# Diagonals of a mixture-of-experts gather made on GpSimd, and a routing with fewer dependent steps

## The chip, the core and the metric

The kernel runs on one core of a Trainium2 chip. The metric is the device time of one execution in microseconds (us), lower is better. PE is TensorE, DVE is VectorE, ACT is ScalarE, POOL is GpSimd and SP is SyncE, which here only issues DMAs.

## The reference

The kernel is a chain of two transformer-like blocks. The part that the change touches is one layer of the first block, a product-key mixture of experts (PEER). For each of 512 tokens and each of 8 heads it scores two sets of 128 sub-keys, takes the best 16 of each, adds them pairwise to 256 candidates, takes the best 16 of these, and so has 128 picks per token out of 16384 experts:

```python
sub_s, sub_i = lax.top_k(s, K)                       # K = 16, of 128 keys, two sets a and b
cand = (sub_s[:, :, 0, :, None] + sub_s[:, :, 1, None, :]).reshape(T, PEER_HEADS, K * K)
top_s, top_i = lax.top_k(cand, K)
k1 = take_along_axis(sub_i[:, :, 0], top_i // K, axis=-1)
k2 = take_along_axis(sub_i[:, :, 1], top_i % K, axis=-1)
expert = k1 * PEER_N_KEYS + k2
g = softmax(top_s)
act = gelu(einsum('td,thkd->thk', hb, expert_u[expert])) * g
return einsum('thk,thkd->td', act, expert_v[expert])
```

Each expert has a row u and a row v of 1024 fp32 numbers, which lie behind each other in the kernel's table (8 KB).

## The kernel before, in words

`peer()` (L1606 to L2028) works on four tiles t of 128 tokens, the tokens on the partitions, and 128 picks i per tile: picks n = 128 t + i from 0 to 511. For each pick POOL issues one indirect gather (L1680) of 128 rows, 1 MB, into one of twelve slots. DVE multiplies the u half with the tokens and sums (dot, L1870; the profile shows a CUSTOM_DVE_ANT_0 and a DVE_READ_ACCUMULATOR2), ACT applies the gelu (`activate`, L1985), `weigh` (L1863, DVE) multiplies the identity with the activation and the softmax weight to a 128x128 diagonal, and PE multiplies the diagonal with the v half and adds into two banks (L1769, two matmuls of 128x512 in fp32). The diagonals lie in a ring of four in `evacuation_tmp`. PE's second matmul counts `used_slot`, and the gather of the pick that is next in the slot waits for it.

The first ten picks (EARLY) take another way: their v rows are weighed and summed on DVE (`sum_early`, L1876 to L1883) while PE still makes the queries and the scores of tile 0, and their slots lie in smaller free buffers. Between these, DVE also splits weights into two parts for PE (`low_piece`, L165).

Routing is cut into 16 units of two heads each, 32 picks. `route(m)` is a generator that DVE's loop drives with `advance(router, steps)`: up to the yield after which other work of the loop goes in between. A unit takes the top 16 with a maximum of eight, an index search and a replacement of these eight, and the same again. `key_digit` turns the index into the two key numbers by a comparison with 0 to 15, a product and a sum. Where instructions depend on each other on DVE, `dve.drain()` stands between them. In the main loop, DVE's order per pick n is dot(n), weigh(n-1), one step of `route` (two for n < 16), and at some picks the layer norm of the tile before. Unit m is routed two units ahead of its picks.

POOL's order is the gathers by n, with a few small norm operations between them. Each engine works its instructions off in the order of its program; engines wait for each other by semaphores.

Of the kernel before, what the change touches and what calls it, by code (L numbers as in the profile page):

```python
# [204 lines left out]
def advance(steps, number):  # L205

    for _ in range(number):
        next(steps, None)
# [1397 lines left out]
def peer(nc, core, d, mod):  # L1606
# [16 lines left out]
    with buffers(nc, qT=[P, PAIRS, SEQ], keysT=[P, PAIRS, PEER_KEYS], scores_even=[P, PAIRS, PEER_KEYS],  # L1623
                 expert=([P, NT, PICKS], U32), sub_s=[P, UNIT_PAIRS, K], sub_i=([P, UNIT_PAIRS, K], U32), sub_f=[P, UNIT_PAIRS, K],
                 top_i=([P, H, K], U32), digit=([P, Q], U32), digit_f=[P, Q], key_f=[P, 2, Q], steps=[P, K],
                 total=[P, H], gates=[P, 2, PEER_HEADS, K], score=[P, PICKS], weight=[P, PICKS]) as (
            qT, keysT, scores_even, expert, sub_s, sub_i, sub_f, top_i, digit, digit_f, key_f, steps, total, gates, score, weight):
        with stage(nc, "peer", "keys_loaded", "queried", "kept", "turned", "cast", "steps_ready", "evacuated", "projected", "key_scored", "copied", "read", "shifted",
# [16 lines left out]
            diagonal = room[:, 1536:2048].rearrange("p (b n) -> p b n", b=DIAGONALS)  # L1645
            cand = sums.rearrange("p h (i j) -> p h i j", i=K)
            key_scores = lambda t: (scores_even, scores_odd)[t % 2]
            first_g, gain, shift = qT[:, 0:KD, 0:P], qT[:, KD:2 * KD, 0:P], qT[:, 0:KD, P:2 * P]
# [11 lines left out]
            @block.gpsimd  # L1660
            def _(pool):
                nc.gpsimd.iota(steps[:], pattern=[[1, K]], base=0, channel_multiplier=0,
                               allow_small_or_imprecise_dtypes=True).then_inc(steps_ready, 1)
                for n in range(total_picks):
# [13 lines left out]
                    elif last_of[n] is not None:  # L1678
# [96 lines left out]
            def _(dve):  # L1775
                def key_digit(a, op, by):

                    nc.vector.tensor_single_scalar(digit[:], top_i[:].rearrange("p h k -> p (h k)"), by, op)
                    dve.drain()
                    nc.vector.tensor_copy(digit_f[:], digit[:])  # L1780
                    yield
                    dve.drain()
                    hit = cand.rearrange("p h i j -> p (h i) j")
                    ids = sub_f[:].rearrange("p (h a) k -> p h a k", a=2)
                    nc.vector.tensor_tensor(hit, steps[:].unsqueeze(1).to_broadcast([P, Q, K]),
                                            digit_f[:].unsqueeze(2).to_broadcast([P, Q, K]), ALU.is_equal)
                    yield
                    dve.drain()
                    nc.vector.tensor_tensor(cand, cand, ids[:, :, a, :].unsqueeze(2).to_broadcast([P, H, K, K]), ALU.mult)
                    yield  # L1790
                    dve.drain()
                    nc.vector.tensor_reduce(key_f[:, a, :], hit, AX.X, ALU.add)
                    yield
                    dve.drain()

                def route(m):
# [4 lines left out]
                    dve.wait_ge(copied, m + 1)  # L1801
                    for g in range(UNIT_PAIRS + 1):
                        if g < UNIT_PAIRS:
                            nc.vector.max(sub_s[:, g, 0:8], values(g))
                        if g:
                            nc.vector.max_index(sub_i[:, g - 1, 0:8], sub_s[:, g - 1, 0:8], values(g - 1))
                            nc.vector.match_replace(spare_keys[:, g - 1, :], sub_s[:, g - 1, 0:8], values(g - 1), LOWEST)
                        yield
                        dve.drain()
                    for g in range(UNIT_PAIRS + 1):  # L1810
                        if g < UNIT_PAIRS:
                            nc.vector.max(sub_s[:, g, 8:16], spare_keys[:, g, :])
                        if g:
                            nc.vector.max_index(sub_i[:, g - 1, 8:16], sub_s[:, g - 1, 8:16], spare_keys[:, g - 1, :])
                        yield
                        dve.drain()
                    nc.vector.tensor_copy(sub_f[:], sub_i[:])
                    half = sub_s[:].rearrange("p (h a) k -> p h a k", a=2)
# [4 lines left out]
                    for h in range(H):  # L1823
                        nc.vector.max(top[:, h, 0:8], sums[:, h, :])
                    yield
                    dve.drain()
                    for h in range(H):
                        nc.vector.max_index(top_i[:, h, 0:8], top[:, h, 0:8], sums[:, h, :])
                        nc.vector.match_replace(spare_sums[:, h, :], top[:, h, 0:8], sums[:, h, :], LOWEST)
                        yield  # L1830
# [3 lines left out]
                    yield  # L1834
# [7 lines left out]
                    nc.vector.memset(top[:, :, 0:1], 0.0).then_inc(shifted, 1)  # L1842
                    yield
                    yield from key_digit(0, ALU.logical_shift_right, 4)
                    yield from key_digit(1, ALU.bitwise_and, K - 1)
                    nc.vector.scalar_tensor_tensor(expert[:, t, Q * j:Q * (j + 1)], key_f[:, 0, :], float(PEER_KEYS), key_f[:, 1, :],
                                                   ALU.mult, ALU.add).then_inc(routed, 1)
# [7 lines left out]
                    dve.drain()  # L1855

                def weigh(n):
                    t, i = divmod(n, PICKS)
                    dve.wait_ge(activated, n + 1)
                    if n >= EARLY + DIAGONALS:  # L1860
                        dve.wait_ge(used_slot, n - EARLY - DIAGONALS + 1)
                    gate = gates[:, t % 2].rearrange("p h k -> p (h k)")[:, i:i + 1]
                    nc.vector.tensor_scalar(diagonal[:, n % DIAGONALS, :], core.ident[:], weight[:, i:i + 1], gate,  # L1863
                                            ALU.mult, ALU.mult).then_inc(weighted, 1)

# [97 lines left out]
                weigh(total_picks - 1)  # L1963
                add_experts(NT - 1)

            @block.scalar
            def _(act):
# [2455 lines left out]
```

## Time and profile before

| | us |
|---|---|
| median of three executions | 4048.19 |
| lowest, highest | 4044.81, 4048.62 |
| span of the profiled execution | 4044.4 |
| gathering stage within it (first routing to the last addition) | about 586 to 1946 |

The profiled execution is not one of the three and has no time but its span. The page gives the share of the span in which each engine was busy; the share of a stage has to be read from windows of that stage. "DMA share" is the mean busy share of the sixteen DMA engines. In lists of waits and in timelines, `<-` names what released the waiting instruction. The trace shows an index search as two instructions (MATCH_VALUE_LOAD and FIND_INDEX8), and a replacement likewise.

### The profile page before, as it was taken

The page shows a single profiled execution, that of the slowest core. Times are in us where ns is not written, and L with a number is a line of the kernel's source. Part 1 is how long each engine was busy: PE and PEld are TensorE (multiplying, and loading weights), DVE is VectorE, ACT ScalarE, POOL GpSimd, SP SyncE. Part 2 cuts the span into 40 slices and gives each one's busy share as a digit, 9 for nine tenths or more (in the row PEclk, how much of TensorE's full clock was granted, in tenths as well). Part 3 has the DMA queues.
Part 4 walks back from the last instruction along what each step waited for, and adds up shares of the span by engine and source line. Part 5 has one row for each costly group of instructions (what it writes and reads, how often), then busy time and mean ns, then how long its engine had stood idle before and what let it go on. Part 6 is the DMA issues. An engine that isn't in the chain of part 4 may idle for free. (4 is left out here: it accounts for less than half of the span.)

```text
span 4044.4 us, 43640 instructions
## 1 busy us (share of the span) xinstructions
PE 3578.5 (88%) x15862; PEld 2432.9 (60%) x15862; DVE 2835.8 (70%) x5100; ACT 844.9 (21%) x1666; POOL 900.3 (22%) x843
## 2 busy tenths in 40 slices
PE   8999988778778777777989998987989999999998
PEld 6778876223223222222667777865767787877876
DVE  7553678878878887875765466767877557757875
ACT  2111122111111111110121135415852302401100
POOL 2010004434433444443000020304730000100000
PEclk9999999999999999999999999998999999999999
DMA  7322228999999999999332232137953223222221
GB/s 291 138 94 94 97 97 314 419 423 423 423 423 423 423 421 417 411 417 417 108 110 90 85 131 89 43 114 293 358 227 93 80 91 97 90 94 95 93 89 70
DMA packets 201217, 880.21 MB, mean 218 GB/s; under 512 B 23934, under 2 KB 28942, under 8 KB 124338
## 3 DMA queue, kind: packets, MB, share of 16 engines
q0 software_dynamic: 93312, 653.49, 39.7%
q1 hardware_dynamic: 102800, 215.64, 16.2%
q10 hardware_dynamic: 4900, 8.42, 0.6%
q8 instruction: 119, 1.95, 0.2%
q14 instruction: 86, 0.70, 0.0%
HBM read 866.40 MB, written 26.81 MB: 221 GB/s over the span
## 5 line engine op out<-in xcount | busy, mean ns | idle before, releaser
L176 PE MATMUL psum<-ring_high,h_features 128*128 128x512 f32 x1128 | 459.0, 407 | 27.2 <-PEq L48 14.3
L130 DVE CAST ring_high<-ring_raw 128x2048 fp32r<-128x2048 f32 (+2 forms) x163 | 187.9, 1153 | 414.5 <-PE psum L178 338.9
L178 PE MATMUL psum<-ring_high,h_features 128*128 128x512 f32 x1128 | 445.6, 395 | 0.0
L177 PE MATMUL psum<-ring_low,h_features 128*128 128x512 f32 x1128 | 445.5, 395 | 0.0
L1769 PE MATMUL psum<-slots_ring,evacuation_tmp 128*128 128x512 f32 x672 | 334.1, 620 | 91.9 <-DVE evacuation_tmp L1863 91.9
L132 DVE TENSOR_TENSOR ring_low<-ring_raw,ring_high 128x2048 fp32r<-128x2048 f32 (+2 forms) x163 | 349.4, 2144 | 12.2
L176 PE MATMUL psum<-h_features,ring_high 128*128 128x512 f32 (+3 forms) x888 | 348.7, 393 | 10.2 <-DVEq L289 3.6
L177 PE MATMUL psum<-h_features,ring_high 128*128 128x512 f32 (+3 forms) x888 | 345.5, 389 | 0.0
L178 PE MATMUL psum<-h_features,ring_low 128*128 128x512 f32 (+3 forms) x888 | 345.4, 389 | 0.0
L1985 ACT ACTIVATE weight<-score 128x1 f32<-128x1 f32 x512 | 103.6, 203 | 1124.8 <-DVE score L1870 1124.6
L1769 PE MATMUL psum<-slots_features,evacuation_tmp 128*128 128x512 f32 x504 | 249.9, 619 | 63.6 <-DVE evacuation_tmp L1863 63.4
L1769 PEld LDWEIGHTS psum<-slots_ring,evacuation_tmp 128*128 128x128 f32 x672 | 114.5, 190 | 310.6 <-DVE evacuation_tmp L1863 227.1
L176 PEld LDWEIGHTS psum<-ring_high,h_features 128*128 128x128 f32 x1128 | 216.3, 192 | 78.5 <-issue 15.3
L1870 DVE CUSTOM_DVE_ANT_0 slots_ring<-slots_ring,h_tokens 128x1024 f32<-128x1024 f32 x168 | 205.6, 1224 | 74.5 <-DMA slots_ring<-in_peer_uv,expert 71.7
L652 POOL TENSOR_SCALAR mean_var<-mean_var 128x1 f32<-128x1 f32 (+3 forms) x25 | 11.3, 452 | 1051.0 <-DVEq L4187 377.6
L178 PEld LDWEIGHTS psum<-ring_high,h_features 128*128 128x128 f32 x1128 | 215.3, 191 | 46.8
L177 PEld LDWEIGHTS psum<-ring_low,h_features 128*128 128x128 f32 x1128 | 216.2, 192 | 42.6 <-issue 0.5
L1680 POOL DMA_INDIRECT slots_ring<-in_peer_uv,expert x168 | 175.0, 1041 | 252.7 <-PE psum L1769 236.6
L1769 PEld LDWEIGHTS psum<-slots_features,evacuation_tmp 128*128 128x128 f32 x504 | 86.2, 190 | 226.6 <-DVE evacuation_tmp L1863 163.7
L1769 PE MATMUL psum<-slots_raw,evacuation_tmp 128*128 128x512 f32 x332 | 165.6, 622 | 46.8 <-DVE evacuation_tmp L1863 46.8
L1769 PE MATMUL psum<-slots_mod,evacuation_tmp 128*128 128x512 f32 x336 | 165.6, 617 | 43.7 <-DVE evacuation_tmp L1863 43.6
L176 PEld LDWEIGHTS psum<-h_features,ring_high 128*128 128x128 f32 (+2 forms) x888 | 165.0, 186 | 50.4 <-issue 7.9
(698 smaller groups left out, 7027.5 us busy)
## 6 DMA issues: line engine op xcount, KB each, us to landing
ring_raw<-in_w_in SPq DMA_DIRECT2D x94, 1024.0 KB, 5.3
ring_raw<-in_w_up_pairs SPq DMA_DIRECT2D x20, 1024.0 KB, 5.1
ada_ring<-in_w_ada POOLq DMA_DIRECT2D x16, 1024.0 KB, 6.0
ring_raw<-in_w_out SPq DMA_DIRECT2D x12, 1024.0 KB, 5.0
ring_raw<-in_w_down SPq DMA_DIRECT2D x10, 1024.0 KB, 4.8
ada_ring<-in_w_ada SPq DMA_DIRECT2D x8, 1024.0 KB, 10.4
ring_raw<-in_peer_w_q SPq DMA_DIRECT2D x8, 1024.0 KB, 5.2
ring_raw<-in_w_ret_out SPq DMA_DIRECT2D x4, 1024.0 KB, 5.0
```

The source lines that it names most:

```text
L130: nc.vector.tensor_copy(high, whole)
L132: return nc.vector.tensor_tensor(low, whole, high.bitcast(F32), ALU.subtract)
L176: nc.tensor.matmul(out, a[0], b[0], start=start, stop=False)
L177: nc.tensor.matmul(out, a[0], b[1], start=False, stop=False)
L178: return nc.tensor.matmul(out, a[1], b[0], start=False, stop=stop)
L652: nc.gpsimd.tensor_scalar(v, v, eps, None, ALU.add).then_inc(done, 1)
L1680: nc.gpsimd.indirect_dma_start(out=slots[slot_of[n]], out_offset=None, in_=rows, in_offset=bass.IndirectOffsetOnAxis(ap=expert[:, t, i:i + ...
L1769: mm = nc.tensor.matmul(banks(t)[q], diagonal[:, n % DIAGONALS, :], slots[slot_of[n]][:, D + q * BANK:D + (q + 1) * BANK], start=i == (0 i ...
L1870: nc.vector.tensor_tensor_reduce(out=u, in0=u, in1=core.h[:, t, :], scale=1.0, scalar=0.0, op0=ALU.mult, op1=ALU.add, accum_out=score[:, i ...
L1985: nc.scalar.activation(weight[:, i:i + 1], score[:, i:i + 1], ACT.Gelu).then_inc(activated, 1)
```

## The change

`weigh` goes from DVE to POOL. POOL issues the gather of pick n and behind it the diagonal of pick n-10 (HELD); the last ten diagonals come after the last gather and wait for their place in the ring. The order of operations in `route` is changed: the searches of the four key sets of a unit stand together with a drain between the groups, and both digits are computed in one go (one comparison of 128x1024, two products of 128x512, one sum), in place of one after the other. The digits use the buffers `sub_i` and `sub_s`, which are free by then. A unit has 18 steps instead of 26. ACT's exponential of the routing's weights comes three picks earlier.

```diff
+HELD = 10
 ... (block.gpsimd)
+                def weigh(n):
+                    t, i = divmod(n, PICKS)
+                    gate = gates[:, t % 2].rearrange("p h k -> p (h k)")[:, i:i + 1]
+                    pool.wait_ge(activated, n + 1)
+                    nc.gpsimd.tensor_scalar(diagonal[:, n % DIAGONALS, :], core.ident[:], weight[:, i:i + 1], gate,
+                                            ALU.mult, ALU.mult).then_inc(weighted, 1)
...
                     ).then_inc(arrived[slot_of[n]], 16)
+                    if n >= EARLY + HELD:
+                        weigh(n - HELD)
...
+                for n in range(total_picks - HELD, total_picks):
+                    pool.wait_ge(used_slot, n - EARLY - DIAGONALS + 1)
+                    weigh(n)
 ... (block.vector, route)
-                    for g in range(UNIT_PAIRS + 1):
-                        if g < UNIT_PAIRS:
-                            nc.vector.max(sub_s[:, g, 0:8], values(g))
-                        if g:
-                            nc.vector.max_index(sub_i[:, g - 1, 0:8], sub_s[:, g - 1, 0:8], values(g - 1))
-                            nc.vector.match_replace(spare_keys[:, g - 1, :], sub_s[:, g - 1, 0:8], values(g - 1), LOWEST)
+                    for g in range(UNIT_PAIRS):
+                        nc.vector.max(sub_s[:, g, 0:8], values(g))
+                        if g % 2:
+                            yield
+                    dve.drain()
+                    for g in range(UNIT_PAIRS):
+                        nc.vector.max_index(sub_i[:, g, 0:8], sub_s[:, g, 0:8], values(g))
+                        nc.vector.match_replace(spare_keys[:, g, :], sub_s[:, g, 0:8], values(g), LOWEST)
                         yield
-                        dve.drain()
...
+                    for a, (op, by) in enumerate(((ALU.logical_shift_right, 4), (ALU.bitwise_and, K - 1))):
+                        nc.vector.tensor_single_scalar(digit[:, a * Q:(a + 1) * Q], top_i[:].rearrange("p h k -> p (h k)"), by, op)
...
+                    nc.vector.tensor_tensor(hit, steps[:].unsqueeze(1).to_broadcast([P, 2 * Q, K]),
+                                            digit_f.unsqueeze(2).to_broadcast([P, 2 * Q, K]), ALU.is_equal)
...
+                    for a in range(2):
+                        own = hit[:, a * Q:(a + 1) * Q, :].rearrange("p (h i) j -> p h i j", h=H)
+                        nc.vector.tensor_tensor(own, own, ids[:, :, a, :].unsqueeze(2).to_broadcast([P, H, K, K]), ALU.mult)
+                    yield
+                    dve.drain()
+                    nc.vector.tensor_reduce(key_f[:], hit, AX.X, ALU.add)
...
-                advance(router, 7)
+                advance(router, 5)
                 early(2)
...
                     dot(n)
-                    if n > EARLY:
-                        weigh(n - 1)
 ... (block.scalar)
-                    if n % Q == Q // 2 + 4 and n // Q + LEAD < NT * UNITS:
+                    if n % Q == Q // 2 + 1 and n // Q + LEAD < NT * UNITS:
                         raise_scores(n // Q + LEAD)
```

What this does to the order of instructions shows at three places. On POOL, in the main stretch (L1680 and L1690 are the same gather before and after, `slots_...` the buffers in which the slots lie), before:

```order
L1680 DMA slots_mod_3962<-in_peer_uv,expert 128x2048 x2
L1680 DMA slots_rows_3963<-in_peer_uv,expert 128x2048
L1680 DMA slots_raw_3967<-in_peer_uv,expert 128x2048 x2
L1680 DMA slots_ring_3964<-in_peer_uv,expert 128x2048 x2
L1680 DMA slots_features_3965<-in_peer_uv,expert 128x2048
L1680 DMA slots_ring_3964<-in_peer_uv,expert 128x2048 x2
```

Only gathers stand there, one behind the other. The rows of the changed kernel in that stretch are:

```order
L1690 DMA slots_features_3965<-in_peer_uv,expert 128x2048
L1669 TENSOR_SCALAR evacuation_tmp<-ident,weight,gates 128x128
L1690 DMA slots_features_3965<-in_peer_uv,expert 128x2048
L1669 TENSOR_SCALAR evacuation_tmp<-ident,weight,gates 128x128
L1690 DMA slots_mod_3962<-in_peer_uv,expert 128x2048
L1669 TENSOR_SCALAR evacuation_tmp<-ident,weight,gates 128x128
L1690 DMA slots_mod_3962<-in_peer_uv,expert 128x2048
L1669 TENSOR_SCALAR evacuation_tmp<-ident,weight,gates 128x128
```

Each gather is now followed by a diagonal (L1669). On DVE, in the picks in which a unit's heads are searched (ISA is the dot and the reading of its sum), before:

```order
L1824 MAX gates<-evacuation_tmp 128x8 x2
L1870 ISA slots_features_3965,score<-slots_features_3965,h_tokens 128x1024
L1870 ISA score 128x1
L1863 TENSOR_SCALAR evacuation_tmp<-ident,weight,gates 128x128
L1828 MAX_INDEX top_i<-gates,evacuation_tmp 128x8
L1829 MATCH_REPLACE evacuation_tmp<-gates,evacuation_tmp 128x256
L1870 ISA slots_features_3965,score<-slots_features_3965,h_tokens 128x1024
L1870 ISA score 128x1
L1863 TENSOR_SCALAR evacuation_tmp<-ident,weight,gates 128x128
L1828 MAX_INDEX top_i<-gates,evacuation_tmp 128x8
```

Each dot is followed by the diagonal of the pick before and by one step of the routing. The changed kernel has there:

```order
L1873 ISA slots_ring_3964,score<-slots_ring_3964,h_tokens 128x1024
L1873 ISA score 128x1
L1821 MAX gates<-evacuation_tmp 128x8 x2
L1822 CAST sub_f<-sub_i 128x64
L1826 MAX_INDEX top_i<-gates,evacuation_tmp 128x8
L1827 MATCH_REPLACE evacuation_tmp<-gates,evacuation_tmp 128x256
L1826 MAX_INDEX top_i<-gates,evacuation_tmp 128x8
L1827 MATCH_REPLACE evacuation_tmp<-gates,evacuation_tmp 128x256
L1873 ISA slots_features_3965,score<-slots_features_3965,h_tokens 128x1024
L1873 ISA score 128x1
L1831 MAX gates<-evacuation_tmp 128x8 x2
L1834 MAX_INDEX top_i<-gates,evacuation_tmp 128x8 x2
```

The diagonal is gone, and a step holds more operations. On DVE ahead of the second early sum (L1876 before, L1879 now, and the rows behind it), behind the dots of picks 3 to 5, before:

```order
L1870 ISA slots_rows_3963,score<-slots_rows_3963,h_tokens 128x1024
L1870 ISA score 128x1
L1817 CAST sub_f<-sub_i 128x64
L1819 TENSOR_TENSOR evacuation_tmp<-sub_s 128x512
L1824 MAX gates<-evacuation_tmp 128x8 x2
L1828 MAX_INDEX top_i<-gates,evacuation_tmp 128x8
L1829 MATCH_REPLACE evacuation_tmp<-gates,evacuation_tmp 128x256
L1876 TENSOR_TENSOR weight<-weight,gates 128x3
L1883 SCALAR_TENSOR_TENSOR mod<-slots_mod_3962,weight,mod 128x1024 x2
L1883 SCALAR_TENSOR_TENSOR mod<-slots_rows_3963,weight,mod 128x1024
```

One maximum group and one search stand between the dots and the sum. The changed kernel has there:

```order
L1873 ISA slots_rows_3963,score<-slots_rows_3963,h_tokens 128x1024
L1873 ISA score 128x1
L1821 MAX gates<-evacuation_tmp 128x8 x2
L1822 CAST sub_f<-sub_i 128x64
L1826 MAX_INDEX top_i<-gates,evacuation_tmp 128x8
L1827 MATCH_REPLACE evacuation_tmp<-gates,evacuation_tmp 128x256
L1826 MAX_INDEX top_i<-gates,evacuation_tmp 128x8
L1827 MATCH_REPLACE evacuation_tmp<-gates,evacuation_tmp 128x256
L1831 MAX gates<-evacuation_tmp 128x8 x2
L1834 MAX_INDEX top_i<-gates,evacuation_tmp 128x8 x2
L1879 TENSOR_TENSOR weight<-weight,gates 128x3
L1886 SCALAR_TENSOR_TENSOR mod<-slots_mod_3962,weight,mod 128x1024 x2
```

Between the last early dot and the sum stand a second search with its replacement, a second group of maxima and two more searches, while the 128x512 sum (L1819) stands ahead of the dots now.

## Rows read from the trace of the kernel before

**Rows 1.** The page: span, and busy time of each engine with its share.

```profile
span 4044.4 us, 43640 instructions
...
PE 3578.5 (88%) x15862; PEld 2432.9 (60%) x15862; DVE 2835.8 (70%) x5100; ACT 844.9 (21%) x1666; POOL 900.3 (22%) x843
```

**Rows 2.** Two windows of 100 us: engines busy, PEclk, DMA share, GB/s.

```profile
1000.00:1100.00 100.00, 79.83 (x164) 27.51 (x163) 85.65 (x215) 10.91 (x43) 48.71 (x46) 1.00 1.01 423
...
1600.00:1700.00 100.00, 77.59 (x159) 26.50 (x157) 81.49 (x197) 10.70 (x42) 44.35 (x43) 1.00 1.00 409
```

**Rows 3.** One of DVE's waits from 700 to 1900: total us, times, longest.

```profile
DVE slots_ring L1870 <- DMA slots_ring<-in_peer_uv,expert: 67.8, 104, 2.0
```

**Rows 4.** DMA issues, 1780 to 1900: count, median us from issue to landing.

```profile
slots_ring<-in_peer_uv,expert POOLq DMA_INDIRECT x16, 23.8
```

**Rows 5.** Timeline from 1200.7: start, us, instruction, idle before and releaser.

```profile
1200.77 1.23 DVE L1870 CUSTOM_DVE_ANT_0 slots_ring<-slots_ring,h_tokens 128x1024 f32<-128x1024 f32 x1 [0.96 <-DMA slots_ring<-in_peer_uv,expert]
...
1202.04 0.20 ACT L1985 ACTIVATE weight<-score 128x1 f32<-128x1 f32 x1 [2.25 <-DVE score L1870]
1202.12 0.95 POOL L1680 DMA_INDIRECT slots_features<-in_peer_uv,expert  x1 [1.50 <-PE psum L1769]
...
1203.25 1.22 DVE L1870 CUSTOM_DVE_ANT_0 slots_features<-slots_features,h_tokens 128x1024 f32<-128x1024 f32 x1 [0.99 <-DMA slots_features<-in_peer_uv,expert]
```

**Rows 6.** Groups of DVE, 700 to 1900: count, busy us, mean ns.

```profile
L1863 DVE TENSOR_SCALAR evacuation_tmp<-ident,weight,gates 128x128 f32<-128x128 f32 x477 | 164.0, 344 | 0.0
```

**Rows 7.** DVE's timeline: the first and the last two slow dots.

```profile
756.79 1.23 DVE L1870 CUSTOM_DVE_ANT_0 slots_mod<-slots_mod,h_tokens 128x1024 f32<-128x1024 f32 x1 [1.05 <-DMA slots_mod<-in_peer_uv,expert]
...
1815.89 1.23 DVE L1870 CUSTOM_DVE_ANT_0 slots_mod<-slots_mod,h_tokens 128x1024 f32<-128x1024 f32 x1 [1.90 <-DMA slots_mod<-in_peer_uv,expert]
...
1895.95 1.23 DVE L1870 CUSTOM_DVE_ANT_0 slots_ring<-slots_ring,h_tokens 128x1024 f32<-128x1024 f32 x1 [1.96 <-DMA slots_ring<-in_peer_uv,expert]
```

**Rows 8.** DMA queue 14: in 1780 to 1900, 1812 to 1816.5, 1892 to 1896.5.

```profile
q14 instruction: 2, 0.02, 0.0%
...
q14 instruction: 1, 0.01, 0.4%
...
q14 instruction: 1, 0.01, 0.5%
```

**Rows 9.** Window between the two slow dots, columns as in rows 2.

```profile
1815.90:1895.90 80.00, 63.48 (x129) 21.68 (x128) 47.81 (x96) 6.49 (x32) 31.64 (x32) 1.00 1.01 420
```

**Rows 10.** Groups of POOL over the whole span.

```profile
L2606 POOL TENSOR_TENSOR hgrn_drop<-logs 128x512 f32<-128x512 f32 x23 | 27.8, 1211 | 27.4 <-DVE queries L2641 27.4
...
L1536 POOL TENSOR_SCALAR mean_var<-mean_var 128x1 f32<-128x1 f32 x12 | 2.7, 226 | 42.1 <-DVEq L3581 38.7 <-DVEq L1594 3.1
```

**Rows 11.** Timeline: POOL beside two-input operations of DVE.

```profile
565.22 1.30 POOL L652 TENSOR_SCALAR mean_var<-mean_var 128x1 f32<-128x1 f32 x1 [5.24 <-DVEq L861]
565.22 1.23 DVE L867 TENSOR_TENSOR h_tokens<-x_tokens,mod 128x1024 f32<-128x1024 f32 x1 [0.17 <-issue]
...
706.01 1.90 POOL L1680 DMA_INDIRECT slots_mod<-in_peer_uv,expert  x1 [1.44 <-PE psum L1769]
```

**Rows 12.** DVE's timeline ahead of the second early sum.

```profile
647.79 0.69 DVE L1819 TENSOR_TENSOR evacuation_tmp<-sub_s 128x512 f32<-128x512 f32 x1
648.60 0.75 DVE L1824 MAX8 gates<-evacuation_tmp 128x8 f32<-128x256 f32 x2
...
650.23 0.15 DVE L1876 TENSOR_TENSOR weight<-weight,gates 128x3 f32<-128x3 f32 x1
```

**Rows 13.** POOL's timeline: the gather of pick 7.

```profile
652.01 1.92 POOL L1680 DMA_INDIRECT slots_mod<-in_peer_uv,expert  x1 [5.91 <-DVE mod L1883]
```

**Rows 14.** Window of 5 us at the start, columns as in rows 2.

```profile
650.00:655.00 5.00, 5.00 (x23) 4.13 (x23) 4.65 (x6) 0.11 (x1) 2.69 (x2) 1.00 0.14 23
```

**Rows 15.** Timeline of the stage's end.

```profile
1938.98 0.70 DVE L1863 TENSOR_SCALAR evacuation_tmp<-ident,weight,gates 128x128 f32<-128x128 f32 x2
...
1939.37 3.70 PE L1769 MATMUL psum<-slots_mod,evacuation_tmp 128*128 128x512 f32 x8 [0.45 <-DVE evacuation_tmp L1863]
```

More of the change, by code:

```diff
@@ L1624, in peer @@
                  expert=([P, NT, PICKS], U32), sub_s=[P, UNIT_PAIRS, K], sub_i=([P, UNIT_PAIRS, K], U32), sub_f=[P, UNIT_PAIRS, K],
-                 top_i=([P, H, K], U32), digit=([P, Q], U32), digit_f=[P, Q], key_f=[P, 2, Q], steps=[P, K],
+                 top_i=([P, H, K], U32), key_f=[P, 2 * Q], steps=[P, K],
                  total=[P, H], gates=[P, 2, PEER_HEADS, K], score=[P, PICKS], weight=[P, PICKS]) as (
-            qT, keysT, scores_even, expert, sub_s, sub_i, sub_f, top_i, digit, digit_f, key_f, steps, total, gates, score, weight):
+            qT, keysT, scores_even, expert, sub_s, sub_i, sub_f, top_i, key_f, steps, total, gates, score, weight):
         with stage(nc, "peer", "keys_loaded", "queried", "kept", "turned", "cast", "steps_ready", "evacuated", "projected", "key_scored", "copied", "read", "shifted",
@@ L1646, in peer @@
             cand = sums.rearrange("p h (i j) -> p h i j", i=K)
+            hit = room[:, 512:1536].rearrange("p (n j) -> p n j", j=K)
+            digit, digit_f = [buf[:].rearrange("p g k -> p (g k)") for buf in (sub_i, sub_s)]
             key_scores = lambda t: (scores_even, scores_odd)[t % 2]
@@ L1775, in _ @@
             def _(dve):
-                def key_digit(a, op, by):
-                    nc.vector.tensor_single_scalar(digit[:], top_i[:].rearrange("p h k -> p (h k)"), by, op)
-                    dve.drain()
[L1780 to L1794, printed above, removed]
                 def route(m):
@@ L1801, in route @@
                     dve.wait_ge(copied, m + 1)
-                    for g in range(UNIT_PAIRS + 1):
-                        if g < UNIT_PAIRS:
-                            nc.vector.max(sub_s[:, g, 0:8], values(g))
-                        if g:
-                            nc.vector.max_index(sub_i[:, g - 1, 0:8], sub_s[:, g - 1, 0:8], values(g - 1))
-                            nc.vector.match_replace(spare_keys[:, g - 1, :], sub_s[:, g - 1, 0:8], values(g - 1), LOWEST)
-                        yield
[L1809 to L1817, printed above, removed]
+                    for g in range(UNIT_PAIRS):
[6 more added lines that the diff above has]
+                        nc.vector.match_replace(spare_keys[:, g, :], sub_s[:, g, 0:8], values(g), LOWEST)
+                        yield
+                    dve.drain()
+                    for g in range(UNIT_PAIRS):
+                        nc.vector.max(sub_s[:, g, 8:16], spare_keys[:, g, :])
+                        if g % 2:
+                            yield
+                    dve.drain()
+                    for g in range(UNIT_PAIRS):
+                        nc.vector.max_index(sub_i[:, g, 8:16], sub_s[:, g, 8:16], spare_keys[:, g, :])
+                    yield
                     half = sub_s[:].rearrange("p (h a) k -> p h a k", a=2)
@@ L1824, in route @@
                         nc.vector.max(top[:, h, 0:8], sums[:, h, :])
+                    nc.vector.tensor_copy(sub_f[:], sub_i[:])
                     yield
@@ L1840, in route @@
                     nc.vector.tensor_tensor(top[:, :, 1:K], top[:, :, 1:K], top[:, :, 0:1].to_broadcast([P, H, K - 1]), ALU.subtract)
+                    for a, (op, by) in enumerate(((ALU.logical_shift_right, 4), (ALU.bitwise_and, K - 1))):
+                        nc.vector.tensor_single_scalar(digit[:, a * Q:(a + 1) * Q], top_i[:].rearrange("p h k -> p (h k)"), by, op)
                     dve.drain()
                     nc.vector.memset(top[:, :, 0:1], 0.0).then_inc(shifted, 1)
+                    nc.vector.tensor_copy(digit_f, digit)
                     yield
-                    yield from key_digit(0, ALU.logical_shift_right, 4)
-                    yield from key_digit(1, ALU.bitwise_and, K - 1)
-                    nc.vector.scalar_tensor_tensor(expert[:, t, Q * j:Q * (j + 1)], key_f[:, 0, :], float(PEER_KEYS), key_f[:, 1, :],
+                    dve.drain()
+                    nc.vector.tensor_tensor(hit, steps[:].unsqueeze(1).to_broadcast([P, 2 * Q, K]),
+                                            digit_f.unsqueeze(2).to_broadcast([P, 2 * Q, K]), ALU.is_equal)
+                    yield
+                    dve.drain()
+                    ids = sub_f[:].rearrange("p (h a) k -> p h a k", a=2)
+                    for a in range(2):
+                        own = hit[:, a * Q:(a + 1) * Q, :].rearrange("p (h i) j -> p h i j", h=H)
+                        nc.vector.tensor_tensor(own, own, ids[:, :, a, :].unsqueeze(2).to_broadcast([P, H, K, K]), ALU.mult)
+                    yield
+                    dve.drain()
+                    nc.vector.tensor_reduce(key_f[:], hit, AX.X, ALU.add)
+                    yield
+                    dve.drain()
+                    nc.vector.scalar_tensor_tensor(expert[:, t, Q * j:Q * (j + 1)], key_f[:, 0:Q], float(PEER_KEYS), key_f[:, Q:2 * Q],
                                                    ALU.mult, ALU.add).then_inc(routed, 1)
@@ L1855, in route @@
                     dve.drain()
[L1857 to L1864, printed above, removed]
                 def dot(n):
```

4 lines of the change are left out of this document (1 added, 3 removed).

## The prediction

> **What bounds the kernel now.** I read the page first. TensorE is busy 88% of the span, VectorE (DVE) 70%, GpSimd (POOL) 22%, ScalarE 21% [rows 1]. These are means over many stages, and the change touches one of them, the gathering from about 586 to 1946 us. So I cut that stage into windows of 100 us. From 700 to 1900 every one of the twelve has a DMA share of at least 1.00; in the two shown, a typical one and the slowest, 423 and 409 GB/s are moved, TensorE is busy 78 to 80 us, DVE 81 to 86 and POOL 44 to 49 [rows 2]. No compute engine is full; the transfers are. The table of waits for the same stretch agrees: DVE's dot products wait for the arrival of their rows, the one group shown 104 times [rows 3]. POOL's gather waits for a slot that TensorE has to free, but that is no sign that slots are short: a gather takes 23.8 us from issue to landing against 2.48 us per pick, so some nine picks are under way [rows 4]. One cycle of the stage reads thus: a dot of 1.23 us starts every 2.48 us, after a wait for DMA of 0.96 to 0.99 us; ACT's activation follows 1.27 us after the start of the dot; POOL issues a gather of 0.95 us after 1.50 us of idleness [rows 5].
>
> So neither the diagonal on DVE (0.344 us, 477 of them in this stretch [rows 6]) nor the routing sets the pace. Making them cheaper buys nothing by itself.
>
> There is a second thing in the rows. Most dots follow each other by 2.48 us, but 26 of those between 750 and 1900 us come 3.4 us after the one before. The first and the last two of them are shown [rows 7]; the wait ahead of the last two is 1.90 and 1.96 us instead of 0.96. Each costs about 0.93 us, 24 us together. Late in the stage, where no routing is left, two of them lie 80 us apart, at 1815.89 and 1895.95. In the DMA view of 1780 to 1900 there are just two packets on queue 14, the instruction fetch, and the short windows before these two dots hold one each [rows 8]. Between the two dots DVE executes 96 busy instructions, 3 for each of 32 picks [rows 9]; with the one wait per pick that is an instruction of its own and not counted as busy, that is 4 a pick, 128. So a fetch of DVE's code comes every 128 of its instructions and holds up the pick then landing by 0.93 us. In the stretch with routing the slow dots lie 38 to 53 us apart, which is 128 instructions of the denser code there. Because DMA is the bound, nothing gives this time back.
>
> **The change part by part.**
>
> *Diagonals leave DVE.* DVE loses one 0.344 us instruction and its waits per pick, POOL gains 502 of them. TensorE has the same instructions. The 173 us that DVE saves lie beside the transfers and are worth nothing. On POOL the diagonal has no row. From below it is bounded by the 0.22 us of a 128x1 tensor_scalar; from above by the 1.21 us of a 128x512 tensor_tensor with four times the elements [rows 10]. A base of 0.22 us and a quarter of the 1.0 us between the two give 0.45 us, and with one input instead of two I take 0.4 us. Gather 0.95, gap 0.2, diagonal 0.4: 1.55 us of 2.48 us, so it fits into the 1.50 us that POOL idles per pick. It is issued behind gather n+10 and waits for the activation of pick n. Queued behind it on POOL is gather n+11, which waits for slot n-1; that slot is freed by TensorE 2 us after diagonal n-1, at about the time the activation of n is there. Nothing is pushed out. A diagonal no longer waits for the next dot, either, so slots come free some 2 us earlier: one more pick under way, no gain when DMA is full. Value 0; bounds 0 and the second rival below.
>
> *Two engines on one port.* POOL operations that meet a dot wait for it: a 128x1 tensor_scalar that takes 0.22 us alone took 1.30 us when it started with a 1.23 us DVE tensor_tensor, and a gather that started inside a dot took 1.90 us [rows 10, 11]. The Trainium skill says the same in "GPSIMD Engine Reference", section 8: GpSimd shares its SBUF interfaces with VectorE, contends with DVE instructions that have two SBUF inputs, and VectorE is about twice as fast on elementwise work. By that rule the diagonal would cost about 0.7 us (an estimate, twice 0.344), up to 1.9 us beside a dot, and POOL would still do one pick per dot; the sum would stay as it is by row and rule, but the second rival gains weight. From the rows: in the steady state the diagonal starts 1.5 us after a dot's start and the next gather at about 2.1 us, before the next dot at 2.48. Once POOL is late by more than 0.4 us, the gather falls into a dot, ends 0.8 us after it (2.03 us from the dot's start), the diagonal runs to 2.5, and the next gather waits for the next dot: one pick per 2.48 us still, with no catching up but no further loss.
>
> *DVE's instruction count.* Without the diagonal and its wait a pick is 2 instructions instead of 4. The routing unit has fewer drains and handles both digits at once. Counted in the two built programs (index searches as two, as the trace shows them), from pick 28 to the last it is 3242 before and 2058 after. At 128 per fetch that is 25.3 and 16.1, some ten fewer (26 to 16). At 0.93 us: **-9.3 us**. POOL's own code grows by about 1000 instructions, eight fetches. What such a fetch costs no row isolates; the ones POOL, ACT and TensorE make before stand at none of the slow dots I could place, so I take 0. Bounds of this term: 0 (the fetch not being the cause, or POOL's doing the same) and -10.
>
> *Start of the stream.* Three steps of routing are run before the second early sum. Before, these are a cast, the 128x512 sum (0.69 us), a maximum for each of the two heads and one search with its replacement; from the maxima to the early sum it is 1.63 us [rows 12], about half for the maxima and half for the search and replacement. In the new code the same three steps hold the cast, maxima, two searches with replacement, maxima again and two more searches, while the 128x512 sum has moved ahead of the dots. That is one more group of 1.63 us and one more search with replacement of 0.8, less the 0.7 of the sum: 1.7 us more. The ten steps ahead of the dots give back an estimated 0.4, since four to six of their nine drains with the gaps behind them go, though the sum has come. The gather that waits for this sum is that of pick 7, at 652.01 after 5.91 us of waiting, and the DMA share is only 0.14 in that stretch [rows 13, 14], so the whole stream starts later: **+1.3 us**, bounds 0 and +1.8. The same delay hits the split of the weights that follows, which TensorE needs before the gather of pick 14; both move together.
>
> *The end.* The last two diagonals are made back to back at 1938.98 (0.70 us for two), because DVE makes one only after the next dot; TensorE then runs 3.70 us of matmuls from 1939.37, to 1943.07, behind which the closing additions stand [rows 15]. After the change the last but one is made one dot earlier, so only the last pick's 1.98 us remains behind the last activation, with POOL's 0.4 instead of 0.35: end about 1941.9. **-1.2 us**, bounds -0.6 and -1.5.
>
> *Routing shorter, ACT's exponential three picks earlier.* Both fall on DVE's and ACT's waits of about 1 and 2.3 us per pick; if DVE has to wait 1.7 us once per unit for the exponential, nine picks under way cover it. 0. The first unit, before the first gather, is about 2.8 us shorter, but the following scores are held by TensorE's queue until 635.6, so 0.
>
> Sum: -9.3 + 1.3 - 1.2 = -9.2 us. The profiled execution's span is 4044.4 us [rows 1] and would be 4035.2; the runs are 4044.8 to 4048.6, so 0.4 to 4.2 us lie around the span, 3.8 at the median. **Predicted 4039 us** against 4048.2.
>
> **The rivals.**
>
> *Nothing measurable.* The slow dots stay, because not DVE's count but all code fetched, POOL's too, sets them, or the transfers have another pace-maker. Then eight new fetches of POOL take back 7.4 of the 9.3 us, the rest is -1.9 + 1.3 - 1.2: about 4046.4, bounds 4045 and 4049. For it: I can place a fetch of queue 14 beside a slow dot, not its engine; against it: 80 us apart is DVE's count, not POOL's.
>
> *Slower: POOL takes the pace.* Place: picks where a two-input routing step (128x512 sum, the 128x1024 comparison, two 128x512 products) fills the gap between two dots. A diagonal that waits there meets the next dot too and then pushes its gather past that dot, 1.2 us of lateness that isn't caught up. Four such steps in each of 14 units make up to 67 us; about 20 us are covered by the nine picks under way. It decides when the diagonal with its waiting takes over 1.4 us in most of these picks. Up to +45, I take +20: 4068 us. For it: [rows 11]; against it: a gather waiting through a dot always gets in at its end, so lateness is bounded as long as the diagonal ends before the next dot does.
>
> *Half.* The fetches go but the start is late by the bound and the end gains nothing: -9.3 + 1.8 - 0.6, 4040 us; with a fetch every 128 falling unluckily, three fewer saved, 4043. This is inside the likeliest case's own range of 4036 to 4044.
>
> **How the numbers follow.** Likeliest, forecast: 0.55. Nothing measurable: 0.28. POOL: 0.17. A measurement of this kernel tells about 0.2%, 8.1 us, from no change. The forecast lies just beyond it at -9.2, so I count 0.50 as faster (4040.1 or below), all from the first case; 0.33 as within, from the second case and the upper part of the first; 0.17 slower. The range reaches from 4034 (all bounds at their best) to 4060, which leaves out about 0.12 of POOL's 0.17 and 0.05 below.
>
> **What would show it.** Right: DMA share still 1.0, dots 2.48 us apart with waits for DMA, about 16 slow dots instead of 26, 64 picks apart where no routing is left; POOL busier by 16 to 25 points per 100 us and still idle before the gather; the gather of pick 7 at a later distance from the early sum; one pick's matmuls behind the last diagonal. Wrong: slow dots as many as before (second case), or DMA share under 0.98 with DVE's waits for DMA longer and POOL's idle time before the gather gone (third case).

## The result, and the profile after

The changed kernel takes 4061.97 us (median of five, 4055.29 to 4065.88) against 4047.19 us before (4044.81 to 4048.62): ratio 1.0038, 95% interval 1.0028 to 1.0049. It is slower by 15 us; the forecast was 4039, the range ended at 4060.

The page of the execution profiled after (4065.88 us by itself, span 4064.2; it is the longest of the five, 3.9 us above their median, so what is read from it lies somewhat high); columns as in [rows 1], then queue 14 (packets, MB, share):

```profile
span 4064.2 us, 42896 instructions
...
PE 3582.5 (88%) x15862; PEld 2441.5 (60%) x15862; DVE 2691.2 (66%) x4550; ACT 845.3 (21%) x1666; POOL 1495.2 (37%) x1345
...
q14 instruction: 80, 0.66, 0.0%
```

POOL went from 22% to 37%. The windows that answer to [rows 2], and a third:

```profile
1000.00:1100.00 100.00, 75.93 (x156) 26.57 (x156) 77.02 (x174) 13.44 (x45) 89.32 (x81) 1.00 1.01 408
...
1300.00:1400.00 100.00, 77.60 (x177) 30.18 (x176) 72.09 (x164) 12.32 (x44) 81.86 (x78) 0.95 0.98 387
...
1600.00:1700.00 100.00, 75.28 (x150) 26.03 (x148) 68.76 (x149) 10.70 (x42) 88.66 (x77) 0.97 0.98 397
```

POOL is busy 82 to 89 of 100 us, and the transfers, at 409 to 423 GB/s in [rows 2], fall to 387, with a DMA share of 0.98 in two of the windows. The transfers run dry: from issue to landing a gather takes 9.0 us here (23.8 in [rows 4]), three to four picks under way instead of nine.

```profile
slots_ring<-in_peer_uv,expert POOLq DMA_INDIRECT x24, 9.0
```

(DMA issues from 1200 to 1400, columns as in [rows 4].) Why POOL is late shows in its groups and its waits from 700 to 1900 (L1690 is the gather, L1669 the diagonal):

```profile
L1669 POOL TENSOR_SCALAR evacuation_tmp<-ident,weight,gates 128x128 f32<-128x128 f32 x466 | 425.1, 912 | 18.0
L1690 POOL DMA_INDIRECT slots_ring<-in_peer_uv,expert x155 | 207.8, 1341 | 38.8 <-issue 26.5 <-PE psum L1784 12.3
```

```profile
POOL slots_ring L1690 <- PE psum L1784: 12.3, 22, 1.6
...
POOL slots_features L1690 <- PE psum L1784: 10.7, 13, 4.1
POOL slots_rows L1690 <- PE psum L1784: 8.5, 6, 3.0
```

A diagonal takes 0.91 us in the mean, a gather 1.34 instead of about 1.04. With all five slot groups, POOL waits for slots 61 times, 44.8 us in all. Before it waited 669 us for them, but then a wait was spare time; now POOL is never ahead (from 700 to 1900 it never waits for an activation), and each one delays a gather. Two of the long ones, in the timeline:

```profile
978.89 3.83 PE L1709 MATMUL psum<-keysT,qT 128*128 128x128 f32 x32
...
984.72 1.92 POOL L1690 DMA_INDIRECT slots_rows<-in_peer_uv,expert  x1 [3.00 <-PE psum L1784]
...
1309.30 1.29 DVE L1900 TENSOR_TENSOR mod<-psum,mod 128x512 f32<-128x512 f32 x2 [4.68 <-PEq L1787]
1309.32 3.83 PE L1709 MATMUL psum<-keysT,qT 128*128 128x128 f32 x32
...
1315.14 1.01 POOL L1690 DMA_INDIRECT slots_features<-in_peer_uv,expert  x1 [4.15 <-PE psum L1784]
```

At a tile's start TensorE makes the scores of the next tile (3.83 us), and POOL waits for a slot meanwhile. DVE, too, waits 4.68 us for the sum of the tile before. The start and the end, answering to [rows 13] and [rows 15]:

```profile
653.50 1.92 POOL L1690 DMA_INDIRECT slots_mod<-in_peer_uv,expert  x1 [7.70 <-DVE mod L1886]
...
1961.35 3.60 PE L1784 MATMUL psum<-slots_mod,evacuation_tmp 128*128 128x512 f32 x8
1965.03 1.29 DVE L1900 TENSOR_TENSOR mod<-psum,mod 128x512 f32<-128x512 f32 x2 [10.86 <-PEq L1787]
```

The closing additions start at 1965.03 instead of 1943.16, 21.9 us later. The last landing is 15.1 us later (1952.91 against 1937.80), the way from there 6.8 us longer: diagonals were so far behind the dots that TensorE had seven picks left, one of them just begun. By pick 28 the stream is only 0.3 us late (a slow dot of before lies ahead of that pick). Between pick 28 and the last, landings exceed 2.48 us apiece by 37.5 us in all instead of 22.7. Where POOL isn't late (first experiment) this excess is 13.2. So, by difference, the fetches gave back some 9.5 us as forecast, and the run-dry stretches cost 24.

### The profile page after: what moved, and what is told of

Its sections match the earlier page's. It is cut to its first block and busy times, and to the rows that moved or that the text cites. A ratio compares the mean times of both kernels' runs of the same rounds, so it can differ in the third digit from the quotient of the medians.

```text
span 4064.2 us, 42896 instructions
## 1 busy us (share of the span) xinstructions
PE 3582.5 (88%) x15862; PEld 2441.5 (60%) x15862; DVE 2691.2 (66%) x4550; ACT 845.3 (21%) x1666; POOL 1495.2 (37%) x1345
## 5 line engine op out<-in xcount | busy, mean ns | idle before, releaser
L1669 POOL TENSOR_SCALAR evacuation_tmp<-ident,weight,gates 128x128 f32<-128x128 f32 x502 | 447.2, 891 | 25.1 <-PE psum L1784 6.1
L1690 POOL DMA_INDIRECT slots_ring<-in_peer_uv,expert x168 | 227.3, 1353 | 48.1 <-issue 28.8
L1873 DVE CUSTOM_DVE_ANT_0 slots_features<-slots_features,h_tokens 128x1024 f32<-128x1024 f32 x126 | 155.7, 1236 | 95.7 <-DMA slots_features<-in_peer_uv,expert 95.6
```

Source lines behind the costliest of these rows:

```text
L1669: nc.gpsimd.tensor_scalar(diagonal[:, n % DIAGONALS, :], core.ident[:], weight[:, i:i + 1], gate, ALU.mult, ALU.mult).then_inc(weighted, 1)
L1690: nc.gpsimd.indirect_dma_start(out=slots[slot_of[n]], out_offset=None, in_=rows, in_offset=bass.IndirectOffsetOnAxis(ap=expert[:, t, i:i + ...
L1873: nc.vector.tensor_tensor_reduce(out=u, in0=u, in1=core.h[:, t, :], scale=1.0, scalar=0.0, op0=ALU.mult, op1=ALU.add, accum_out=score[:, i ...
```

## The experiments

Times are medians; ratios are to the kernel before, measured beside each of the four series of experiments on the same chip (4046.09, 4047.57, 4046.17 and 4046.22 us).

**Diagonals by ScalarE, new routing.** POOL's `weigh` goes; ACT has it behind each `activate(n)`, with a wait for the place in the ring:

```diff
+                    act.drain()
+                    nc.scalar.activation(weight[:, i:i + 1], weight[:, i:i + 1], ACT.Copy, scale=gate)
...
+                    nc.scalar.activation(diagonal[:, n % DIAGONALS, :], core.ident[:], ACT.Copy, scale=weight[:, i:i + 1]).then_inc(weighted, 1)
```

> The new routing, but the diagonal is made by ScalarE (the weight times the gate, then the identity times that, two activations per pick) and neither by GpSimd nor by VectorE. Theory A (GpSimd sets the pace: each gather and each diagonal waits for a two-input operation of VectorE, so gathers are issued ever later and the transfers run dry): GpSimd is idle again before each gather, some nine picks are under way, and the terms of the prediction remain: about ten slow dots fewer (-9.3), start +1.5, end -1, so 4036 to 4042 us against 4047. Theory B (the new routing, with its 128x1024 comparison and longer steps, is what makes dots late): as slow as the changed kernel, 4055 or more.

Measured: 4036.21, ratio 0.9973 (0.9963 to 0.9982). 16 slow dots. The new routing isn't the fault, and the terms other than POOL's add up as forecast: the closing additions start 8.8 us earlier than before.

```profile
1934.34 1.29 DVE L1888 TENSOR_TENSOR mod<-psum,mod 128x512 f32<-128x512 f32 x2 [3.20 <-PEq L1775]
```

**New routing alone.** `weigh` stands on DVE as in the kernel before, everything else as changed.

> The new routing alone: VectorE makes the diagonals as in the kernel before. Theory A: no loss from GpSimd; VectorE executes about 3020 instructions from pick 28 on instead of 3242, so about 24 slow dots instead of 26 (-1.7), start +1.5, so 4047 us within 3. Theory B: 4055 or more.

Measured: 4048.60, ratio 1.0004 (0.9995 to 1.0013), 25 slow dots. As theory A has it.

**Old routing, diagonals on GpSimd.** The kernel before with the change's POOL part only.

> The old routing, with the diagonal on GpSimd behind the gather issued ten picks later. Theory A: GpSimd is busy about 88 of 100 us and the picks under way fall below three, as in the changed kernel; slow dots about 18 (-7), no late start, transfers run dry for some 20 to 26 us and the end is 7 us longer: 4060 to 4070 us. Theory B: without the new routing nothing is late, 4040 or less.

Measured: 4046.83, ratio 0.9995 (0.9985 to 1.0005). POOL is busy 89 of 100 us and picks under way fall to two or three, as A has it, but the time misses A by 13 us, and B too. POOL waits only 25.5 us for slots here. The eleven executions spread from 4035.80 to 4052.37 us, so the 4046.83 is not a sharp figure.

**Distance six.** HELD 6, and a wait that longer distances get from the slots:

```diff
-HELD = 10
+HELD = 6
...
+                    if n >= EARLY + DIAGONALS:
+                        pool.wait_ge(used_slot, n - EARLY - DIAGONALS + 1)
```

> The changed kernel, but each diagonal comes behind the gather issued six picks later instead of ten (with a wait for its place in the ring). Theory A: GpSimd has the same work and is as late; transfers run dry as before, at best six picks are under way from the start, but about four fewer diagonals are left after the last gather, so the end is some 5 to 7 us shorter: 4052 to 4062 us. Theory C (the distance of ten is the fault: slots stay full because the diagonal stands behind a gather of a much later pick): 4042 or less.

Measured: 4039.82, ratio 0.9985 (0.9974 to 0.9995). A falls: POOL does the same work, as busy (91 of 100 us from 1000 on), and all of the loss is gone; its waits for slots sum to 3.7 us. Few picks under way are not the loss by themselves, either: from issue to landing a gather takes 8.6 us here (1200 to 1400), no more than the 9.0 us of the changed kernel. C's time holds; whether the distance itself is the cause is taken up below.

**Addition later.** `if t and i == 4` becomes `i == 7`.

> The changed kernel with one edit: the addition of a tile's experts on VectorE comes after the eighth dot of the next tile (i == 7) instead of the fifth. Theory D (two parts: GpSimd in step with the dots lets the picks under way fall, and a diagonal that is behind gather n+10 is then ten minus the picks under way behind its dot, so that the addition waits for diagonals of the tile before, 4.7 and 3.6 us, and at the end 10.9 instead of 3.5): the two waits inside the stage go, the closing one and GpSimd's pace stay, 6 to 10 us less than the changed kernel, about 4052 where before is 4046. Theory A (only GpSimd's pace, with the picks under way): no change, within 2 us of the changed kernel, 4060.

Measured: 4062.59, ratio 1.0030 (1.0017 to 1.0043). DVE's waits for the sum are gone inside the stage, the lost time isn't; waits for slots are 44.9 us. So DVE's wait was a sign of the lag and not what costs, and D falls.

**Every second diagonal.** Only odd picks by POOL, even ones by DVE, each with a semaphore of its own.

> The changed kernel, but only the diagonals of odd picks are made by GpSimd; VectorE makes the even ones as in the kernel before. Theories A and D: GpSimd has time again, gathers no longer end in step with the dots, seven or more picks are under way throughout; about 20 slow dots (-5.6), start +1.5, so 4041 to 4045 us where before is 4046. If half of the loss stays with half of the diagonals (each costs its share): about 4052.

Measured: 4043.24, ratio 0.9984 (0.9974 to 0.9994). Seven or more picks under way, 20 slow dots. POOL with time to spare loses nothing.

**Two drains more per pick** in the kernel before:

```diff
                     dot(n)
+                    dve.drain()
+                    dve.drain()
```

> The kernel before with two drains more on VectorE in each of the 502 picks after the early ones, which leave the work as it is. If each 128 of VectorE's instructions cost 0.93 us through their fetch, 966 more instructions make 33 slow dots instead of 26 and 7 us more, 4053 where before is 4046; where no routing is left the slow dots come about 22 picks apart instead of 32. If slow dots come at their own times and not by VectorE's count: no change, 4046 within 2.

Measured: 4053.22, ratio 1.0013 (1.0005 to 1.0022), 5.7 us. The dots wait for DMA as before, but the slow ones are 34; late in the stage (DVE's timeline) they come 52.9 and 55.3 us apart, 21 and 22 picks, 6 instructions each, so 128 again (80 us in [rows 7]). Queue 14 carries 94 packets over the whole program, 86 before, 8 more for two drains in each of 502 picks.

```profile
1823.24 1.22 DVE L1870 CUSTOM_DVE_ANT_0 slots_mod<-slots_mod,h_tokens 128x1024 f32<-128x1024 f32 x1 [1.62 <-DMA slots_mod<-in_peer_uv,expert]
...
1876.15 1.23 DVE L1870 CUSTOM_DVE_ANT_0 slots_ring<-slots_ring,h_tokens 128x1024 f32<-128x1024 f32 x1 [1.65 <-DMA slots_ring<-in_peer_uv,expert]
...
1931.40 1.23 DVE L1870 CUSTOM_DVE_ANT_0 slots_features<-slots_features,h_tokens 128x1024 f32<-128x1024 f32 x1 [1.57 <-DMA slots_features<-in_peer_uv,expert]
```

**ScalarE and an earlier start.** The first experiment's kernel, with

```diff
-                advance(router, 3)
                 sum_early(*EARLY_BATCHES[1])
                 low_piece(nc, core, dve, first + 3, 1, cast, 6)
-                advance(router, 5)
+                advance(router, 8)
```

> The kernel of the first experiment (new routing, diagonals by ScalarE) with the three routing steps ahead of the second early sum moved behind it. If the start of the stream is what these steps cost: the gather of pick 7 comes about 4 us earlier than in that kernel (654.0), and the time falls by 3 to 4 us, to about 4032 to 4033 where before is 4046. If something else holds that gather: no change, 4036.

Measured: 4032.22, ratio 0.9951 (0.9938 to 0.9963), 15 us faster than before and the best version here. The gather of pick 7 is at 648.82 (653.98 in the first experiment):

```profile
648.82 1.92 POOL L1683 DMA_INDIRECT slots_mod<-in_peer_uv,expert  x1 [3.55 <-DVE mod L1874]
```

**Distance nine and eight.** As six, with HELD 9 and 8.

> The changed kernel with the diagonals nine picks behind the gathers instead of ten, and the wait for the place in the ring. Theory E (a slot is freed by diagonal n, which is made only behind gather n+10, and gather n+12 wants it: two picks of GpSimd's are all that TensorE has, so whatever holds TensorE up makes GpSimd wait, 45 us in the changed kernel against 4 us at a distance of six): with three picks between, GpSimd's waits for slots fall to 10 to 25 us, and the time to 4047 to 4053 where before is 4046 and ten is 4061. Theory F (each pick of distance costs its share, 22 us over four picks, by the lag of the diagonals): 4055 to 4057.

> The same at a distance of eight. Theory E: with four picks between diagonal and gather the waits for slots are nearly gone (under 10 us), and the time is that of a distance of six within 3 us, 4039 to 4043 where before is 4046. Theory F: halfway, 4049 to 4052.

Measured: 4037.06 at nine, ratio 0.9977 (0.9968 to 0.9987), and 4035.62 at eight, 0.9973 (0.9961 to 0.9984). F falls. E is right that the waits go, but too mild at nine, where it had 10 to 25 us of waits left and a time of 4047 or more: 3.7 us are left, and one pick more of room takes the whole loss away. Two views of distance nine, groups and waits of POOL from 700 to 1900 (L1692 gather, L1671 diagonal), beside those of the changed kernel above:

```profile
L1671 POOL TENSOR_SCALAR evacuation_tmp<-ident,weight,gates 128x128 f32<-128x128 f32 x479 | 471.4, 984 | 61.7 <-ACT weight L1986 32.0 <-PE psum L1785 13.1
L1692 POOL DMA_INDIRECT slots_ring<-in_peer_uv,expert x159 | 193.0, 1214 | 27.0 <-issue 26.4 <-PE psum L1785 0.7
```

```profile
POOL evacuation_tmp L1671 <- ACT weight L1986: 32.0, 33, 3.9
...
POOL slots_features L1692 <- PE psum L1785: 1.3, 5, 0.6
POOL slots_rows L1692 <- PE psum L1785: 0.7, 2, 0.5
```

The diagonal is as slow (0.98 us) and POOL as busy, 88 of 100 us, as in the changed kernel. What is gone is the waiting for slots; instead POOL gets far enough ahead to wait for activations, 32 us, and for places in the ring, 13 us. All its waits together are no shorter than in the changed kernel (48.8 us against 44.8); they no longer stand before gathers.

**Old routing by ScalarE, and by GpSimd at six.**

> The old routing with the diagonals made by ScalarE. VectorE executes about 2276 instructions from pick 28 to the last, against 3242 before and 2058 with the new routing, so about 18 slow dots and -7 us; the start isn't late (0 instead of +2) and the end about 1 us shorter: 4038 where before is 4046, about 2 us over the kernel with the new routing and ScalarE. If the new routing, and not the count of VectorE's instructions, made that kernel fast: 4046.

> The old routing with the diagonals on GpSimd six picks behind the gathers (with the wait for the ring). Theory E: waits for slots go here too (26 us at a distance of ten), the closing wait is 3 us instead of 10.8, no late start, about 18 slow dots: 4036 to 4041 where before is 4046. If with the old routing the distance doesn't matter: as at ten, 4046 to 4047.

Measured: 4035.47, ratio 0.9970 (0.9961 to 0.9979), 18 slow dots; and 4038.11, ratio 0.9980 (0.9971 to 0.9989), waits for slots 1.4 us. Fewer DVE instructions are worth about the same with either routing (10.7 us here, 9.9 with the new one), and the distance matters with the old one as well.

**Which of the three: room, distance, or the added wait.** Ten with the wait for the ring; then one slot fewer in the main stretch (`range(4, SLOTS_UV - 1)` and a period of eleven) at nine and at eight.

> The changed kernel at its distance of ten, with the wait for the place in the ring added ahead of each diagonal, as the kernels with nine, eight and six have it. Theory E (room of two picks between a diagonal and the gather that wants its slot): as slow as the changed kernel, 4057 to 4065 where before is 4046, GpSimd waits some 45 us for slots. Theory G (the added wait changes the step in which GpSimd and VectorE meet, and the distance does not matter): 4040 or less.

> Distance nine, with eleven slots instead of twelve in the main stretch, so again two picks of room. Theory E: slow again, 4052 to 4066 where before is 4046, though the same distance with twelve slots took 4037; GpSimd waits some 40 us for slots. Theory F (the distance itself): as with twelve slots, 4035 to 4041.

> Distance eight with eleven slots, three picks of room: the control for the run with nine. Theory E: 4034 to 4042, no more than 10 us of waits for slots. If eleven slots by themselves are too few: as slow as the run with nine.

Measured, with the others of this series (room is slots less distance, waits are POOL's for slots from 700 to 1900):

| slots | distance | room | waits, us | median | ratio (95%) |
|---|---|---|---|---|---|
| 12 | 10 (changed kernel) | 2 | 44.8 | 4061.97 | 1.0038 (1.0028 to 1.0049) |
| 12 | 10, ring wait | 2 | 48.4 | 4063.32 | 1.0043 (1.0029 to 1.0056) |
| 11 | 9 | 2 | 43.1 | 4061.07 | 1.0036 (1.0022 to 1.0049) |
| 12 | 9 | 3 | 3.7 | 4037.06 | 0.9977 (0.9968 to 0.9987) |
| 11 | 8 | 3 | 4.9 | 4037.12 | 0.9978 (0.9969 to 0.9987) |
| 12 | 8 | 4 | 3.1 | 4035.62 | 0.9973 (0.9961 to 0.9984) |
| 12 | 6 | 6 | 3.7 | 4039.82 | 0.9985 (0.9974 to 0.9995) |

The pair at distance nine decides: with twelve slots fast, with eleven as slow as the changed kernel. Theory E holds, F and G fall. The long waits with eleven slots at nine:

```profile
POOL slots_features L1692 <- PE psum L1785: 11.9, 12, 4.2
POOL slots_mod L1692 <- PE psum L1785: 8.8, 11, 3.0
```

## Why the prediction was wrong, step by step

**The step that failed** is the wait for a slot, put at 0: "Queued behind it on POOL is gather n+11 ... Nothing is pushed out". The prediction worked it out for diagonals made as soon as their activation is there. Its step on a late POOL, "no catching up but no further loss", then left the slot out. Measured, POOL waited 44.8 us for slots from 700 to 1900, and gathers were held back by it. Diagonal n stands behind gather n+10 and frees, by way of TensorE, the slot of gather n+12, so a late diagonal makes the next gather but one late, and with it the diagonal behind that gather, n+2. That is a loop of two picks: diagonal 0.45, TensorE 1.98, gather 1.01, gaps 0.3, 3.7 us for two picks at best. Two picks at the stage's pace of 2.48 us allow 4.96. A diagonal that meets a dot takes 1.28, a gather 1.8 to 1.9; with both in one turn it is 5.4, and any other work of TensorE (the scores) comes on top. So POOL can fall behind and not catch up. With one more pick of room the same 5.4 us have 7.4. That the room decides is shown by the table; the arithmetic of the loop is worked out from the rows and not measured apart.

The diagonal itself was mis-sized, too: 0.4 us forecast, 0.91 in the mean, and POOL is 41 points busier from 1000 to 1100 instead of 16 to 25. But at distance nine it takes 0.98 and nothing is lost, so this size alone did not decide.

**"One more pick under way, no gain".** Wrong in sign: nine became three to four and at times one, and the end grew by 6.8 us instead of shrinking by 1.2. Without the loop the end is as forecast: 4.5 us from the last landing to the closing additions by ScalarE and 4.2 at distance nine, 5.4 before.

**DVE's code fetches, -9.3 us: right.** 26 slow dots became 16 in the first experiment and at distances eight and nine. Two drains more per pick made them 34 and cost 5.7 us, where 7 had been worked out. It is DVE's count that goes with the slow dots, and not that of all packets: from 720 to 1900 queue 14 carries 33 packets before, with 26 slow dots, and 38 in the first experiment, with 16. Why other engines' fetches hold no landing up stays open.
The prediction's "about 1000 instructions, eight fetches" for POOL is twice too many: in the trace POOL has 496 instructions more from pick 28 on, its waits counted, so about four fetches. They were put at 0, so the sum does not change.
The Trainium skill, "Advanced Engine Details and Errata", section ISA Cache, gives a line of 16 KB for 256 instructions. By division that is 64 bytes each, and the packets of queue 14, 8.1 KB here (0.70 MB in 86), would hold 127 such instructions (an estimate); the runs count 128, so a fetch here is half such a line.

**The start, +1.3 us: about right.** The gather of pick 7 is 1.5 us later in the changed kernel, 2.0 in the first experiment, just over the bound of 1.8; moving the steps away made that gather 5.2 us earlier.

**Routing at 0: right**, with diagonals on DVE the new routing measures 1.0004. For the saved 173 us of DVE no run stands apart from the fetches: with the old routing and ScalarE the closing additions come 9.8 us earlier than before (1933.31), of which eight slow dots fewer are 7.4 and the shorter end 0.9, so little is left for them.

**The rival "POOL takes the pace"**, at 0.17 and 4068, named the side and the engine but not the mechanism. The stretched diagonals are there at distance nine as well, POOL 88 of 100 us busy, and cost nothing there: my argument against it, one pick per dot with no further loss, holds as long as no slot is waited for.
That DVE's operations with two inputs in SBUF contend with GpSimd is what the Trainium skill says ("GPSIMD Engine Reference", section 8), and the rows agree, 0.45 us alone and 1.28 beside a dot. Its factor of about two on elementwise work is 1.3 for this diagonal (0.45 against 0.344).

Open: why the old routing at distance ten waits for slots 25.5 us and not 45. Its two-input steps are shorter, but no run here changes that alone.

## What to carry to other kernels

When an operation that frees a buffer moves behind the issue of a later transfer on the same in-order engine, count the loop: the operation, its consumer, the transfer that wants the buffer, and how many steps of the pace lie between (buffers less distance). Here a wait that had been spare time became the bound once the engine had no slack left; one step more of room turned 15 us lost into 9 us gained. And where transfers are the bound, look for what makes single ones late: here each 128 instructions of VectorE held one landing up by 0.93 us.

## What the runs showed of the hardware

An engine at 88 to 91% busy need not cost anything: POOL was that full from 700 to 1900 at distances nine and eight, faster than the kernel before; part of that time its operations wait out a dot (1.28 us for a diagonal that takes 0.45 alone). A diagonal of 128x128 takes 0.45 us on GpSimd alone, 0.344 on VectorE, and on ScalarE 0.40 with a product of 0.30 ahead of it. About a thousand drains more on VectorE, which leave the work as it is, cost the kernel 5.7 us.
